# A diffusion layer on one core: modulation weighings spread over 32 projection tiles, and orders changed in the expert stage and at its end

**Profile.** The page is one execution under the profiler, slowest core; times in us unless marked ns, Lnnn a source line. Parts: engine busy times, 40 slices in busy tenths (PEclk is TensorE's granted clock), DMA queues, the critical chain, the costliest instruction groups (busy, mean ns, idle before and its releaser), DMA issues.

```text
span 989.1 us, 15361 instructions
## 1 busy us (share of the span) xinstructions
PE 889.0 (90%) x4475; PEld 731.1 (74%) x4476; DVE 568.6 (57%) x675; ACT 397.2 (40%) x518; POOL 396.1 (40%) x355
## 2 busy tenths in 40 slices
PE   3899899999999799999878998999999999988855
PEld 1787688788888688888867887777778778766631
DVE  2866546548468644543857777475544544456706
ACT  1331202012103355442137876474544544445704
POOL 3055134335237212223025767355434254255515
PEclk9999999999999799999898999999999999998976
DMA  8756523524323312144837999987866576584346
GB/s 304 292 181 207 214 82 88 164 71 142 91 65 103 132 43 85 64 160 175 306 123 265 330 349 363 328 311 248 273 211 200 185 252 192 192 293 110 103 115 277
DMA packets 53085, 190.25 MB, mean 192 GB/s; under 512 B 18089, under 2 KB 18729, under 8 KB 37425
## 3 DMA queue, kind: packets, MB, share of 16 engines
q1 hardware_dynamic: 45602, 169.51, 47.5%
q0 software_dynamic: 6400, 20.11, 8.8%
q10 hardware_dynamic: 1040, 0.07, 0.1%
HBM read 168.60 MB, written 24.22 MB: 195 GB/s over the span
## 4 chain that ended last, share of the span: by engine, by line
PE 64%; DVE 7%; issue 5%; POOL 5%; ACT 3%; DMA 3%; POOLq 1%; DVEq 0%; ACTq 0%; SPq 0%
PE ps L1863 7%; PE ps L1827 4%; PE ps L1828 4%; PE ps L1829 4%; PE ps L2019 4%; PE ps L2020 3%; PE ps L2021 3%; PE ps L2022 3%; PE ps L2024 3%; PE ps L2043 3%; PE ps L2023 3%; PE ps L2045 3%; PE ps L2044 3%; PE ps L1921 3%; PE ps L1923 3%
## 5 line engine op out<-in xcount | busy, mean ns | idle before, releaser
L1074 ACT ACTIVATE pr_hi<-raw_gu 128x1024 fp32r (+1 forms) x128 | 132.2, 1057 | 89.8 <-PE ps L2024 54.8
L710 POOL TENSOR_TENSOR mx<-taps,eye 128x640 f32<-128x640 f32 x64 | 102.3, 1623 | 134.2 <-PE ps L1863 134.0
L1507 DVE TENSOR_TENSOR pr_lo<-raw_gu,pr_hi 128x1024 fp32r<-128x1024 f32 x96 | 115.5, 1244 | 62.3 <-ACT pr_hi L1074 60.8
L789 POOL TENSOR_TENSOR pr_lo<-raw_gu,pr_hi 128x1024 fp32r<-128x1024 f32 x32 | 82.6, 2582 | 116.1 <-ACT pr_hi L1074 109.3
L1827 PE MATMUL ps<-wi_hi,sp_hi 128*128 128x512 f32 x256 | 104.1, 407 | 2.7 <-DVE sp_lo L1243 2.4
L1504 DVE TENSOR_TENSOR pr_lo<-raw_d,pr_hi 128x1024 fp32r<-128x1024 f32 x48 | 71.0, 1511 | 59.8 <-ACT pr_hi L1068 59.8
L1828 PE MATMUL ps<-wi_lo,sp_hi 128*128 128x512 f32 x256 | 101.1, 395 | 0.0
L1829 PE MATMUL ps<-wi_hi,sp_lo 128*128 128x512 f32 x256 | 101.1, 395 | 0.0
L1068 ACT ACTIVATE pr_hi<-raw_d 128x1024 fp32r (+1 forms) x64 | 67.2, 1061 | 67.0 <-PE ps L2024 66.0
L2019 PE MATMUL ps<-pr_hi,xt_hi 128*128 128x512 f32 x176 | 72.7, 413 | 19.6 <-POOL pr_lo L789 10.1
L1863 PEld LDWEIGHTS ps<-mx,ut 128*128 128x128 f32 x640 | 76.3, 195 | 9.2 <-ACT ut L952 5.2
(11 more groups left out here) (233 smaller groups left out, 1782.0 us busy)
## 6 DMA issues: line engine op xcount, KB each, us to landing
raw_d<-in_w_down SPq DMA_DIRECT2D x32, 1024.0 KB, 7.1
raw_gu<-in_w_gate SPq DMA_DIRECT2D x32, 1024.0 KB, 6.6
raw_gu<-in_w_up SPq DMA_DIRECT2D x32, 1024.0 KB, 7.1
ada_stage<-in_w_ada SPq DMA_DIRECT2D x64, 256.0 KB, 2.7
stage<-in_w_in SPq DMA_DIRECT2D x8, 1024.0 KB, 7.7
ada_first<-in_w_ada SPq DMA_DIRECT2D x3, 2048.0 KB, 15.3
xv<-in_x SPq DMA_DIRECT2D x4, 1024.0 KB, 16.7
f_rows<-zrow SPq DMA_DIRECT2D x8, 512.0 KB, 4.5
```

The source lines that it names most:

```text
L710: pool.tensor_tensor(mx[:, n % MSLOTS, :, :].rearrange("p d (i c) -> p d i c", i=NT), taps[:, q % 2, g, :].rearrange("p (d i) -> p d i", d ...
L1074: act.activation(pr_hi[:, slot_, :].rearrange("p (g n) -> p g n", g=2), raw_gu[:, bass.ds(q, 1), :, k, :].rearrange("p o g n -> p (o g) n" ...
L1507: dve.tensor_tensor(pr_lo[:, slot_, :].rearrange("p (g n) -> p g n", g=2), raw_gu[:, bass.ds(q, 1), :, k, :].rearrange("p o g n -> p (o g) ...
```

**Starting point.**

- median of 3 runs: 989.35 us
- the profiled execution: its own time, its span: 990.78 us, 989.1 us
- TensorE matmuls busy: 889.0 us (90%)
- VectorE busy: 568.6 us (57%)
- ScalarE busy: 397.2 us (40%)
- GpSimd busy: 396.1 us (40%)
- share of TensorE in the chain that ended last: 64%
- from issue to landing, median: a piece of `w_ada`, a 1 MB half of `w_in`: 2.7 us, 7.7 us

**Computes.**

```python
mod = silu(c) @ w_ada + b_ada                     # (1, 6*D): sh1, sc1, ga1, sh2, sc2, ga2
h = rmsnorm(x, g_mix_pre) * (1 + sc1) + sh1
a, gt = split(h @ w_in + b_in, 2)                 # projection, D -> 2*D
u = depthwise_conv(a * sigmoid(gt), w_dw, b_dw)   # 31 taps along the tokens
y = silu(layernorm(u)) @ w_out + b_out
x = x + ga1 * rmsnorm(y, g_mix_post)
h2 = rmsnorm(x, g_ffn_pre) * (1 + sc2) + sh2
# each token goes to 2 of 16 experts; f = sum of gate * (silu(h2 @ w_gate) * (h2 @ w_up)) @ w_down
x = x + ga2 * rmsnorm(f, g_ffn_post)
```

**Modification.** The weighings leave their fixed places and follow a table (`WEIGHED`), at most three to a tile, behind `evacuate` and ahead of the next quarter's last splits; sums and rows have tables too. SyncE's loads are set by the number m of the piece: the bias row and the `w_in` halves of the next quarter now go ahead of pieces 8, 23 and 42. GpSimd's second scatter of a supertile goes behind its low part of slot 3. TensorE does the down product of a second tile by pairs of k, with separate waits for the two halves of the output; the matmuls that added the residual are gone, VectorE adds all eight tiles, and TensorE reads the last step's words ahead of the stage.

```diff
 CHUNKS = 6
 RING = 4
-W_LATE = 10
+WEIGHED = {1: (0,), 2: (1,), 3: (2,), 4: (3,), 5: (4,), 6: (5,), 7: (6,), 8: (7, 8), 9: (9, 10, 11), 10: (12, 13),
+           11: (14, 15), 13: (16, 17), 14: (18, 19, 20), 15: (21, 22, 23), 16: (24, 25, 26), 17: (27, 28, 29),
+           18: (30, 31), 20: (32, 33), 21: (34, 35, 36), 22: (37, 38, 39), 23: (40, 41, 42), 24: (43, 44, 45),
+           25: (46, 47), 27: (48, 49), 28: (50, 51, 52), 29: (53, 54, 55), 30: (56, 57, 58), 31: (59, 60, 61)}
+SUMMED = {12: (0, 0), 13: (0, 1), 19: (1, 0), 20: (1, 1), 26: (2, 0), 27: (2, 1)}
+ROW_AT = {17: 0, 24: 1, 31: 2}
 KB = 1024
 DG = D + NE
...
                 sp.dma_start(f_in[:, i, :], zrow[:, :]).then_inc(f_zeroed, 16)
-            for q in range(NQ):
-                for h in range(2):
-                    sp.wait_ge(wi_lo_done, 4 * q + (2 * h + 2))
-                    if q == NQ - 1:
-                        sp.dma_start(stage[:, h, :].rearrange("p (k n) -> p k n", k=2), w_out_t[:, 2 * h:2 * h + 2, :]).then_inc(stage_loaded[h], 16)
-                    else:
-                        load_win(q + 1, h)
-                for n in range(2 * KT):
-                    if q == 0 and 5 <= n < 5 + NT:
-                        zero_f(n - 5)
-                    if q == 0 and n == 2:
-                        load_x(3)
-                    if q == 0 and n == 4:
-                        load_small()
-                    if q >= 2 and n == 4:
-                        load_bdw(q)
-                    if q > 0 and n in (3, 5):
-                        store_total(q - 1, n // 2 - 1)
-                    if q > 0 and n == 8:
-                        load_total(q - 1)
-                    if q > 0 and n == 14:
-                        store_row(q - 1)
-                    if 1 <= q < NQ - 1 and n == 12:
-                        sp.wait_ge(m_done, QG * q)
-                        load_taps(q + 1)
-                    load_ada(q, n)
-                if q < NQ - 1:
-                    load_bin(q + 1)
+            def refill_win(q, h):
+                sp.wait_ge(wi_lo_done, 4 * q + (2 * h + 2))
+                if q == NQ - 1:
+                    sp.dma_start(stage[:, h, :].rearrange("p (k n) -> p k n", k=2), w_out_t[:, 2 * h:2 * h + 2, :]).then_inc(stage_loaded[h], 16)
+                else:
+                    load_win(q + 1, h)
+            refill_win(0, 0)
+            refill_win(0, 1)
+            for m in range(2 * KT * NQ):
+                q, n = m // (2 * KT), m % (2 * KT)
+                if m == 1:
+                    load_x(3)
+                if m == 2:
+                    load_small()
+                if 3 <= m < 7:
+                    zero_f(2 * m - 6)
+                    zero_f(2 * m - 5)
+                if m == 8:
+                    load_bin(1)
+                    refill_win(1, 0)
+                    refill_win(1, 1)
+                if m == 23:
+                    load_bin(2)
+                    refill_win(2, 0)
+                if m == 25:
+                    refill_win(2, 1)
+                if m == 42:
+                    load_bin(3)
+                    refill_win(3, 0)
+                if m == 44:
+                    refill_win(3, 1)
+                if m in (26, 45):
+                    load_bdw(2 if m == 26 else 3)
+                if m in (27, 46):
+                    sp.wait_ge(m_done, QG * (1 if m == 27 else 2))
+                    load_taps(2 if m == 27 else 3)
+                if q > 0 and n in (2, 3):
+                    store_total(q - 1, n - 2)
+                if q > 0 and n == 8:
+                    load_total(q - 1)
+                if q > 0 and n == 14:
+                    store_row(q - 1)
+                load_ada(q, n)
             for h in range(2):
...
                 sp.dma_start(f_all[:, ts, :], f_in[:, ts, :]).then_inc(fl[j], 16)
             out_t = out.rearrange("b (a i) d -> (b a) i d", i=NT)
-            for i in range(0, NT, 2):
-                sp.wait_ge(oa_done, i // 2 + 1)
+            for i in range(NT):
+                sp.wait_ge(o_done, i + 1)
                 sp.dma_start(out_t[:, i, :], x1[:, i, :]).then_inc(stored, 16)
-                sp.wait_ge(o_done, i // 2 + 1)
-                sp.dma_start(out_t[:, i + 1, :], x1[:, i + 1, :]).then_inc(stored, 16)
             sp.wait_ge(h2_stored[0], ONE_DMA + 16 * (NT // 2))
             sp.wait_ge(h2_stored[1], ONE_DMA + 16 * (NT // 2))
...
                 with pool.If(((w2 >> 17) & 1) > 0):
                     gather(s + 2, 1, w.cn + 1 + w.hn, w.nbn + w.hn + 1)
-                scatter_both(s - 1, w.hp, w.nbp, w.cp)
+                before = (s - 1) + 0
+                n = (s - 1) + 1
+                scatter(0, 2 * (s - 1), w.cp + 1, before, n, w.nbp)
                 with pool.If(s + 1 < st):
                     low(12 * s + 19, w.en & 1, 0, 7, False).then_inc(pr_lo_pool, 1)
                 with pool.Else():
                     pool.wait_ge(tables, 1)
+                with pool.If(w.hp > 0):
+                    n = w.nbp + 1
+                    scatter(1, 2 * (s - 1) + 1, w.cp + 2, w.nbp, n, None)
                 pool.wait_ge(tables, 1)
...
                 if i == NT - 1:
                     split_lo(1, 0)
-                    weigh(0, W_LATE - 1)
                     split_lo(1, 1)
                 evacuate(0, i)
                 if i >= 1:
                     gate(0, i - 1)
-                    for n in (2 * i - 2, 2 * i - 1):
-                        if n < W_LATE - 1:
-                            weigh(0, n)
+                    for m in WEIGHED[i]:
+                        weigh(0, m)
             split_lo(1, 2)
             split_lo(1, 3)
             gate(0, NT - 1)
-            for n in range(W_LATE, 2 * NT):
-                weigh(0, n)
-            def weighed_before(q, i):
-                if q == 1:
-                    return ((), (), (0,), (2, 3), (4, 5, 6), (7, 8, 9), (10, 11), (12, 13))[i]
-                return ((), (0,))[i] if i < 2 else (2 * i - 2, 2 * i - 1)
             for q in range(1, NQ):
                 p = q - 1
-                t0 = 1 if q == 1 else 0
                 for i in range(NT):
-                    for n in weighed_before(q, i):
-                        weigh(q, n)
+                    tile_ = NT * q + i
                     if i == NT - 1 and q < NQ - 1:
                         split_lo(q + 1, 0)
                         split_lo(q + 1, 1)
                     evacuate(q, i)
-                    if t0 <= i < t0 + 2:
-                        summed_row(p, i - t0)
-                    if i == t0 + 1:
-                        weigh(q, 1)
                     if q == 1 and i == 1:
                         dve.wait_ge(f_zeroed, 16 * NT)
-                    if i == 6:
-                        row_of(p)
                     if i > 0:
                         gate(q, i - 1)
+                    if i in (3, 5, 7):
+                        convolved(p, i // 2 - 1)
+                    if tile_ in SUMMED:
+                        summed_row(*SUMMED[tile_])
+                    if tile_ in ROW_AT:
+                        row_of(ROW_AT[tile_])
+                    for m in WEIGHED.get(tile_, ()):
+                        weigh(m // (2 * KT), m % (2 * KT))
                     if q == NQ - 1:
                         dve.wait_ge(v_done, ONE + 2 * QB)
                         quarter_moments(i, 0)
                         quarter_moments(i, 1)
-                    if i in (3, 5, 7):
-                        convolved(p, i // 2 - 1)
                 if q < NQ - 1:
                     split_lo(q + 1, 2)
                     split_lo(q + 1, 3)
                 gate(q, NT - 1)
-                weigh(q, 2 * NT - 2)
-                weigh(q, 2 * NT - 1)
+                if q == NQ - 1:
+                    weigh(q, 2 * KT - 2)
+                    weigh(q, 2 * KT - 1)
                 convolved(p, QB - 1)
...
                 dve.scalar_tensor_tensor(out=f_all[:, i, :], in0=f_all[:, i, :], scalar=sf[:, 2, i:i + 1], in1=g3[:, :],
                                          op0=ALU.mult, op1=ALU.mult).then_inc(fg_done, 1)
-                if i % 2 == 1:
-                    dve.wait_ge(fg_done, i + 1)
-                    dve.tensor_tensor(x1[:, i, :], x1[:, i, :], f_all[:, i, :], ALU.add).then_inc(o_done, 1)
+                dve.wait_ge(fg_done, i + 1)
+                dve.tensor_tensor(x1[:, i, :], x1[:, i, :], f_all[:, i, :], ALU.add).then_inc(o_done, 1)
...
                 for i in range(NT):
                     project(q, i)
-                    t0 = 1 if q == 1 else 0
-                    if t0 <= i < t0 + 2:
-                        total(q - 1, i - t0)
+                    if NT * q + i in SUMMED:
+                        total(*SUMMED[NT * q + i])
                     if i == 0:
                         turn(q - 1, 0)
...
                     last.then_inc(d1_done if h else d0_done, 1)
+            def down_second(before):
+                pe.wait_ge(y0_done, ONE + before)
```

(41 more changed lines are left out.)

**Effect.** About level: a run takes 0.32% less time than it did.

| | before | after |
|---|---|---|
| median, 20 runs each | 990.13 us (987.07 to 992.62) | 986.59 us (984.77 to 989.97) |
| ratio | | 0.9968, 95% interval 0.9958 to 0.9978 |
| span of the profiled execution | 989.1 us | 985.5 us |

A forecast was written before the change was run, and what follows sets the result against it. TensorE, busy 90% of the span, was taken to bound the kernel throughout. From 989.35 us, 13.3 us removed and 10 us added gave 986.05 us, predicted as 986.0 us, with 8 chances in 10 for 977 to 992 us.

The forecast's parts named there:

- The bias row of the second quarter goes out early: Behind the first quarter: the bias row goes out eight pieces earlier, removing TensorE's wait for its chain; 4.3 us gained.
- Pieces 23 and 42 queue behind the bias row and 1 MB: Two quarter boundaries: both pieces, weighed ahead of the next quarter's last splits, cost TensorE 3 us at each.
- Three weighings ahead of the last gate: Tile 31: three weighings, the third not yet loaded, stand ahead of the last gate; 4 us lost.
- GpSimd's low part and the down product of the second tile: Expert stage: gains 4 us of 10.1 us waits for GpSimd's slot 3 low part, 2 of 3.4 us behind output half.
- The end: End of kernel: last down product starts about 5 us earlier without residual matmuls ahead; VectorE's eight tiles give back 2 us.

**Why the prediction was right in the sum and wrong in most of its terms.**

The forecast was 986.0 us and the time 986.59 us, a ratio of 0.9968 (0.9958 to 0.9978). It subtracted 13.3 us and added 10 us; the two traces, compared at the same instructions, show gains of 24.0 us and losses of 20.4 us. The main cause of the small outcome is this: the change gains about 10.6 us in the expert stage and at the end (with the projection alone put back the kernel took 979.89 us), and its projection costs some 7 us net, because at three places a weighing stands ahead of work that TensorE needs while its piece of `w_ada` has not landed. With the weighings at two of the three places moved one tile later, a few later ones shifting with them, and nothing else changed, the kernel took 976.49 us, 10.7 us less than as changed. (Differences between runs are taken from their ratios to the kernel before on the same chip.)

1. *The bias row of the second quarter goes out early; 4.3 us gained.* Right in kind. Some 5.5 us came (tile 15 was emptied at 171.21 us before and at 165.67 us with the early row and the first quarter as before). This is by subtraction, as the early row was not taken back alone. TensorE's idle time between these tiles fell by 4.6 us; the rest fits the clock, since behind the old wait of 4.3 us the granted clock stood at 0.57 from 121 to 125 us.

2. *Nothing was forecast for the first quarter.* The step that is missing. Weighing one piece to a tile, with the small loads two pieces earlier, keeps VectorE from idling for a piece that SyncE can issue only after sixteen small loads (10.5 us of issuing), and tile 7 is emptied 5.0 us sooner. With that part alone put back the kernel took 991.72 us, 4.3 us more than as changed.

3. *Pieces 23 and 42 queue behind the bias row and 1 MB; 3 us lost at each of the two quarter boundaries.* The mechanism was right, the term was mis-sized: 5.75 and 5.7 us. The wait itself was 4.1 and 3.8 us, and each was followed by some 4 us at a granted clock of 0.63 and 0.57. The Trainium skill ("DMA: Bandwidth & Descriptors", Queues, rings and completion order) says that each SDMA engine takes its descriptors in ring order; the trace agrees, with piece 42 issued at 235.25 us behind those loads and weighed at 241.28, 6.0 us later, against a median of 2.7 us from issue to landing.

4. *Three weighings ahead of the last gate; 4 us lost.* Mis-sized again, 9.0 us: the two small operations that make a modulation row (1.8 us, beside GpSimd's work), two weighings, 2.1 us for a piece not landed and the moments all came ahead of the gate, TensorE waited 6.9 us and then ran 6 us at a clock of 0.50. With part of it undone (the row made a tile earlier, two weighings ahead of the emptying of the tile, one behind the gate) TensorE's wait fell by 2.3 us and the next stage began 2.7 us sooner.

5. *GpSimd's low part and the down product of the second tile; 4 + 2 us gained.* The waits were sized about right, and the clock was left out. From the first expert matmul to the last transposes TensorE's idle time fell by 4.2 us (28.7 to 24.5), and its nearly equal number of matmuls took 6.1 us less (402.6 to 396.6) as the granted clock rose from 0.97 to 0.99 (of these, 2.7 to 3.0 us also differ between traces that have the same code in this stage). The wait for GpSimd's low part in the gate and up product fell from 10.1 to 5.1 us, but the waits for the low parts in the down product and from VectorE rose by 2.4 and 2.0 us. With GpSimd's order alone put back, both scatters ahead of its low part, the kernel took 993.89 us, so the order is worth about 7 us where 4 were forecast. The down product of the second tile was not tried alone: by subtraction (10.6 less 7 for the order and 1.9 for the end) it is worth some 2 us, by the traces of the kernel before and of the one with GpSimd's order put back 0.5 us (431.3 against 430.8). What it is worth stays open.

6. *The end: 5 us gained, 2 us given back.* Mis-sized in both halves, near in the sum. The last down product did start 4.9 us earlier (939.24 us against 944.13), but ran its first 4 us at a clock of 0.57, where it had followed the residual matmuls at full clock; it ended 3.6 us earlier. VectorE's eight additions took 20.8 us where its work had taken 18.7 us, though it waited some 0.44 us for a factor only twice instead of six times. But before, ScalarE's last copy came behind them and ended 19.8 us after the first normalisation, so only 1.0 us was given back there, and to the end of the kernel nothing: from the first normalisation it is 23.95 us against 24.25. With the end alone put back, TensorE and ScalarE adding the even tiles again, the kernel took 988.68 us, 1.9 us more than as changed, with intervals that overlap a little. Reading the step's words early did nothing to be seen: TensorE's first work behind the last transposes begins at 939.24 us, as it did at 939.30, each time behind more than 3 us that the profile puts down to nothing.

So the total came out right by luck, because terms too small on both sides cancelled: the gains were short by about 10.7 us and the losses by about 10.4.

**What to carry to other kernels.**

When work for later is spread over a loop, list for each piece what stands behind it on its engine and what stands ahead of its transfer in the queue; a piece that may not have landed belongs behind the last thing that the bottleneck engine needs, and above all at the turn of a stage, where the next stage's large loads go out. Price a wait of TensorE of the size seen here at 1.3 to 1.5 times its length (5.75 us lost for a wait of 4.1, 5.7 for 3.8, 9.0 for 6.9), unless the rows behind it show the clock at full. And when a row of waits should shrink, ask two things that the row does not show: whether other rows of the stage take up what leaves it, and how slow the matmuls are behind its long pieces. In the expert stage here the waits fell by 4.2 us and the matmuls' own time by 6.1 us.

**What the runs showed of the hardware.**

- Behind four waits of TensorE of 3.7 to 6.9 us in the kernel after, the mean granted clock over the next 4 to 6 us was 0.50 to 0.63, from its lower level of 1.2 GHz up to a mixture with the upper of 2.4 GHz (172, 243, 312 and 939 us), and 1.00 or 0.97 after that. Behind a fifth, of 3.7 us, ahead of the first expert matmul at 513.85 us, it was 0.50 for 4 us and 0.76 over the next 4. A wait of 0.6 us before the last gate in the kernel before left it at 1.00.
- The eight residual matmuls, thought to be pure cost, had the clock up by their end: the last 24 matmuls took 6.0 us behind them at a clock of 1.00, in the kernel before and in the one with the end alone put back, and 7.4 us without them.
- Sixteen loads of 31 KB took SyncE 10.5 us to issue in the kernel before and 12.2 us in the kernel after, 0.65 to 0.76 us each, and the load behind them waited for all.
- GpSimd's small power operation took 0.57 us alone and 1.48 to 1.54 us when VectorE ran an operation of 1.22 to 1.28 us with operands in SBUF. The Trainium skill ("SBUF — State Buffer", SBUF: two separate sides) describes the port pair that the two share as a lock held for a whole instruction; the trace agrees: GpSimd's operation, started beside one of VectorE's, ended 0.4 us after it (969.80 against 969.40 us in the kernel before).
